# The last two experts of a Trainium2 mixture-of-experts kernel: both gate/up products first, then both down products, and the root of the last norm on ScalarE

## The chip, the cores and the metric

The kernel runs on one core of one Trainium2 chip. The metric is the device time of one execution in microseconds (us), as the median of three runs. Engines are called by their short names: PE (TensorE: matmuls and the loading of their stationary operand), ACT (ScalarE), DVE (VectorE), POOL (GpSimd) and SP (SyncE, which here only issues transfers). PSUM is the memory that PE writes; it has 8 banks of 128 x 512 float32.

## The reference

The program is one layer of a hybrid encoder on 256 tokens (and 16 learned meta tokens) of width 2048: RMSNorm, an input projection, an RG-LRU group and a differential-attention group, an output projection, and then a mixture of 16 SwiGLU experts. What matters here is its end:

```python
y = jnp.zeros_like(xt)
for e in range(N_EXPERTS):                       # 16 experts, d_expert 512
    he = jax.nn.silu(xt @ w_gate[e]) * (xt @ w_up[e])
    y = y + gate[:, e:e + 1] * (he @ w_down[e])
...
out = rmsnorm(h, final_norm_g)                   # h = h + y, then the last norm
return out[:, N_META:]
```

Each token goes to two experts of one group, so an expert sees a list of at most 64 tokens at a time here.

## The kernel before

**Units.** The experts are worked off as units k = 0 to 15. A unit gathers its (up to) 64 tokens into `x_t`, multiplies them with gate and up, turns the result, applies SwiGLU, multiplies with down, and spreads the 64 rows back over the 256 tokens with a 0/1 matrix `back`, which DVE makes from the unit's token list (`turn_back_list`). `A` = 14 and `B` = 15 are the last two units. The 12 weight tiles of a unit have 1 MB each: 8 of gate and up (`HID_PAIRS`), 4 of down (`FC`). The last unit's down tiles come as 8 halves of 512 KB. SP issues them in the order that `number(k, j)` gives, into 14 slots; a slot is loaded again once `pair_used` says that PE is done with it. `number` is also what PE uses to find a tile.

**On PE.** `hidden(..., j, ...)` is one of 8 steps of gate/up (8 matmuls in the profile), and needs both tiles of its pair (j even and j + 1). `turn` transposes the copied result (4). `down(f)` is one of 4 steps of down (8 matmuls in the profile). The last unit has `half_down(f, b)` instead: half b of the columns, 4 matmuls, into bank 0 (b = 0) or 7 (b = 1). `sums` (4 matmuls) spreads a quarter of the result over 128 tokens: two banks, from the high part `y_hi` and the low part `y_lo`. There are four `sums` a unit, and each is followed on DVE by an `add` that scales with the gate and adds to `h_res`. `SUMS` says into which pair of banks each goes.

**On ACT and DVE.** For a unit ACT copies the gate/up result to SBUF (`gu_sb`) and takes the tanh of the turned gate half (`hidden_out`), then copies the down result to `y_hi` (`y_high`). DVE makes `h_f` from tanh and products (`swiglu`) and the rest `y_lo` (`y_low`, and `last_rest` for a half of the last unit). All engines run their own instructions in program order and wait for each other with semaphores, so the order in the code is the order in time.

**The end before.** PE runs `unit_hidden(A)`, then steps 0 to 3 of B's gate/up with A's `turn` behind step 1, then A's four `down`, then B's steps 4 to 7 with one of A's `sums` behind each, then B's `turn`, `half_down` of all four f for b = 0, and those of b = 1 mixed with B's `sums`. The weight tiles are ordered to match: B's gate/up 0 to 3, A's down, B's gate/up 4 to 7, B's down.

**The last norm.** A row of `h_res` is complete after four adds of B. ACT squares and sums each half row (`Square` with an accumulated sum, `y_sq`), DVE turns the first half's sum into a mean part (`y_mean`), DVE `mean(t)` adds the second (`y_ms`), POOL raises it to the power -0.5 (`y_rstd`, line 630), and then DVE writes three of the four output pieces (`whole`, line 1376) and ACT the fourth (line 882, `scaled`). SP stores (0,0), (1,0), (0,1), (1,1) in this order, 512 KB each.

The functions that the change touches, with the lines that the profile names:

Of the kernel before, what the change touches and what calls it, by code (L numbers as in the profile page):

```python
# [7 lines left out]
P = 128  # L8
D = 2048
# [15 lines left out]
C = 64  # L25
# [113 lines left out]
def build(nc, x, meta_tokens, norm1_g, w_in, conv_w, conv_b, gate_a_w, gate_a_b, gate_x_w, gate_x_b,  # L139
# [3 lines left out]
    with ExitStack() as ctx:  # L143
# [108 lines left out]
        sel = small("sel", [P, NT, QUAD, 2, C], F32R)  # L252
        sel_x = small("sel_x", [P, NT, 1, 2, C], F32R)
        rt = small("rt", [P, 20, NT, NE])
# [19 lines left out]
        def turned_parts(bank):  # L274
# [53 lines left out]
        fgain_spread, fgain_out, y_half, y_mean, scaled = (sem("fgain_spread"), sem("fgain_out"), sem("y_half"),  # L328
                                                           sem("y_mean"), sem("scaled"))
# [66 lines left out]
        SUMS = {A: (5, 1, 5, 1), B: (5, 1, 3, 5)}  # L396
# [145 lines left out]
        def _(eng):  # L542
# [84 lines left out]

            for t in range(NT):
                eng.wait_ge(y_ms, t + 1)
                eng.tensor_tensor(stat[:, YRS + t:YRS + t + 1], stat[:, YRS + t:YRS + t + 1], stat[:, NH:NH + 1], ALU.pow)\  # L630
                   .then_inc(y_rstd, 1)

        @block.scalar
        def _(eng):
# [209 lines left out]
            for k in range(B):  # L844
# [30 lines left out]
            for m in range(4):  # L875
# [3 lines left out]
                               ACT.Square, accum_out=stat[:, YSQ + 2 * t + i:YSQ + 2 * t + i + 1]).then_inc(y_sq, 1)  # L879
            eng.wait_ge(y_rstd, 2)  # L880
# [5 lines left out]
        def _(eng):  # L886
# [428 lines left out]
            for k in range(B):  # L1315
# [27 lines left out]
                if u == QUAD - 1 and g + 2 < QUADS:  # L1343
                    eng.wait_ge(S.x_gathered, GROUPS * (g + 2))
                    select_quad(g + 2)
            y_low(S, A)
            for m in range(4):
                add(S, A, m, A, m // 2, m % 2, SUMS[A][m])
            swiglu(S, B, 2, h_f2)
            turn_back_list(S, B, QUADS - 1, tok[:, (QUADS - 1) % 2, QUAD - 1, 0:1])  # L1350
# [5 lines left out]
            last_rest(0)  # L1356
            for m in range(4):
                if m == 2:
                    last_rest(1)
                add(S, B, m, B, m % 2, m // 2, SUMS[B][m])  # L1360
                if m > 1:
                    t = m - 2
# [4 lines left out]
            def mean(t):  # L1367
# [545 lines left out]
```

## Time and profile before

| | us |
|---|---|
| median of 3 runs (lowest to highest) | 888.95 (888.75 to 890.22) |
| profiled execution, its time | 888.56 |
| profiled execution, its span on the core | 886.8 |
| PE busy in the span | 841.4 |
| DVE, ACT, POOL busy | 401.1, 276.4, 46.4 |
| last tile of the last unit landed | 862.7 |
| last matmul starts | 873.6 |
| last `add` ends | 876.1 |

The span runs from the first to the last instruction of the profiled execution; its time is 1.76 us more. A time in a row below is counted from the start of the span. The granted clock of PE is given as a share of full speed: 1.00 is 2.4 GHz, 0.50 is 1.2 GHz.

### The profile page before, as it was taken

To read this page: it belongs to the slowest core of one execution; us is meant where nothing else is said; L and a number is where in the kernel's file an instruction comes from. 1 tells how busy PE (TensorE), PEld (TensorE's weight loads), DVE (VectorE), ACT (ScalarE), POOL (GpSimd) and SP (SyncE) were. 2 spreads that over 40 slices of the span, in tenths; PEclk is the share of its full clock that TensorE was granted. 3 is DMA by queue.
4 is the path that set the end of the run, shared out by engine and by line. 5 is a ranking of instruction groups with operands and counts; after the bars stand their busy time and mean duration, and the time that the engine had idled before them with its cause. 6 is when DMAs were issued, how large, how long until landed. Compare 5 with 4: busy or idle time off the path is not lost.

```text
span 886.8 us, 12352 instructions
## 1 busy us (share of the span) xinstructions
PE 841.4 (95%) x4981; PEld 553.5 (62%) x4981; DVE 401.1 (45%) x602; ACT 276.4 (31%) x447; POOL 46.4 (5%) x81
## 2 busy tenths in 40 slices
PE   7999999999999999999999999999999998889973
PEld 7999999999999888886544344443443333323321
DVE  6855555567778755554123222232222312221135
ACT  5444444446787644423111011110111101001103
POOL 4000000001232200000000000000000000000000
PEclk8999999999999999999999999999999999999997
DMA  9555555566656389567999999999999999999972
GB/s 253 150 144 142 142 143 145 149 183 169 190 162 188 124 316 360 191 254 299 357 401 421 422 421 419 422 420 421 421 421 421 422 421 422 421 422 420 422 300 96
DMA packets 128815, 266.42 MB, mean 300 GB/s; under 512 B 9618, under 2 KB 93683, under 8 KB 104435
## 3 DMA queue, kind: packets, MB, share of 16 engines
q1 hardware_dynamic: 128594, 265.76, 80.1%
q8 instruction: 31, 0.51, 0.2%
q14 instruction: 12, 0.10, 0.0%
q10 hardware_dynamic: 178, 0.05, 0.0%
HBM read 263.69 MB, written 2.10 MB: 300 GB/s over the span
## 4 chain that ended last, share of the span: by engine, by line
PE 77%; DMA 17%; DVE 2%; ACT 1%; SPq 1%; issue 0%; POOL 0%; DVEq 0%; ACTq 0%
PE ps L1696 19%; DMA w_slot<-in_exp_w_up 16%; PE ps L1412 9%; PE ps L1413 9%; PE ps L1417 9%; PE ps L1713 8%; PE ps L1587 6%; PE ps L1723 3%; PE ps L1594 3%; PE ps L1669 2%; DMA raw<-in_w_in 1%; PE ps L1490 1%; PE ps L1840 1%; PE ps L1659 1%; SPq L478 1%; PE ps L1468 1%
## 5 line engine op out<-in xcount | busy, mean ns | idle before, releaser
L1696 PE MATMUL ps<-w_slot,x_t 128*64 128x512 f32 x1024 | 242.1, 603 | 12.9 <-DMA w_slot<-in_exp_w_up 12.9
L1412 PE MATMUL ps<-xt_hi,w_hi 128*128 128x272 f32 (+1 forms) x640 | 163.8, 290 | 2.1 <-DVE xt_lo L920 2.1
L1696 PEld LDWEIGHTS ps<-w_slot,x_t 128*64 128x64 f32 x1024 | 76.9, 136 | 138.6 <-issue 137.8
L1413 PE MATMUL ps<-xt_lo,w_hi 128*128 128x272 f32 (+1 forms) x640 | 160.3, 286 | 0.0
L1235 DVE SCALAR_TENSOR_TENSOR h_res<-ps,gates,h_res 128x1024 f32<-128x1024 f32 x64 | 82.1, 1284 | 152.4 <-PE ps L1723 152.4
L908 DVE TENSOR_TENSOR w_lo<-raw,w_hi 128x2048 fp32r<-128x2048 f32 x56 | 127.8, 2286 | 41.5 <-ACT w_hi L653 41.5
L653 ACT ACTIVATE w_hi<-raw 128x2048 fp32r<-128x2048 f32 x56 | 107.2, 1915 | 92.1 <-DMA raw<-in_w_in 51.9
L1412 PEld LDWEIGHTS ps<-xt_hi,w_hi 128*128 128x128 f32 x640 | 120.9, 189 | 5.6 <-issue 5.2
L1413 PEld LDWEIGHTS ps<-xt_lo,w_hi 128*128 128x128 f32 x640 | 120.8, 189 | 0.3
L1713 PE MATMUL ps<-w_slot,h_f 128*64 128x512 f32 x480 | 108.6, 604 | 8.1 <-DVE h_f L1244 8.1
L833 ACT ACTIVATE gu_sb<-ps,tok 128x512 f32<-128x512 f32 x16 | 11.0, 690 | 252.0 <-PE ps L1696 252.0
L1417 PE MATMUL ps<-xt_hi,w_lo 128*128 128x272 f32 (+1 forms) x640 | 87.7, 285 | 0.0
L1417 PEld LDWEIGHTS ps<-xt_hi,w_lo 128*128 128x128 f32 x640 | 82.3, 189 | 0.0
L1713 PEld LDWEIGHTS ps<-w_slot,h_f 128*64 128x64 f32 x480 | 40.6, 138 | 66.5 <-issue 55.2
L1228 DVE TENSOR_TENSOR y_lo<-ps,y_hi 128x1024 fp32r<-128x1024 f32 x15 | 18.3, 1223 | 103.0 <-ACT y_hi L827 103.0
L1587 PE MATMUL ps<-w_hi,mix_hi 128*128 128x512 f32 x128 | 50.1, 392 | 0.0
L1587 PE MATMUL ps<-w_hi,mix_lo 128*128 128x512 f32 x128 | 49.9, 390 | 0.0
L827 ACT ACTIVATE y_hi<-ps 128x1024 fp32r<-128x1024 f32 x15 | 15.4, 1024 | 108.1 <-PE ps L1713 108.1
L1723 PEld LDWEIGHTS ps<-y_hi,back 64*128 64x128 f32 x128 | 12.0, 184 | 53.5 <-issue 29.2
L1723 PE MATMUL ps<-y_hi,back 64*128 64x512 f32 x128 | 32.2, 499 | 1.4 <-DVE y_lo L1353 1.4
L1594 PE MATMUL ps<-w_lo,mix_hi 128*128 128x512 f32 x128 | 32.2, 392 | 0.0
L811 ACT ACTIVATE x_t<-ps,g2pc 128x256 f32<-128x256 f32 x64 | 25.5, 479 | 19.5 <-PE ps L1669 19.2
(244 smaller groups left out, 774.9 us busy)
## 6 DMA issues: line engine op xcount, KB each, us to landing
w_slot<-in_exp_w_gate SPq DMA_DIRECT2D x64, 1024.0 KB, 22.6
w_slot<-in_exp_w_up SPq DMA_DIRECT2D x64, 1024.0 KB, 24.1
w_slot<-in_exp_w_down SPq DMA_DIRECT2D x60, 1024.0 KB, 22.2
raw<-in_w_in SPq DMA_DIRECT2D x40, 1024.0 KB, 5.7
raw<-in_w_out SPq DMA_DIRECT2D x16, 1024.0 KB, 5.0
w_slot<-in_exp_w_down SPq DMA_DIRECT2D x8, 512.0 KB, 16.3
h_res<-in_x SPq DMA_DIRECT2D x2, 1024.0 KB, 6.3
out<-yout SPq DMA_DIRECT2D x4, 512.0 KB, 4.5
```

Of the source, the lines that this page charges most:

```text
L653: eng.activation(w_hi[s][:, :, :], raw[s][:, :, :], ACT.Copy).then_inc(hi_ready, 1)
L811: eng.activation(x_row(g, kc), ps[:, (1, 7)[n % 2], j * QUAD * C:(j + 1) * QUAD * C].rearrange("p (u s) -> p u s", u=QUAD), ACT.Copy, scal ...
L908: eng.tensor_tensor(w_lo[s][:, :, :], raw[s][:, :, :], w_hi[s][:, :, :].bitcast(F32), ALU.subtract)\
L1235: return eng.scalar_tensor_tensor(out=h, in0=ps[:, bank:bank + 2, :], scalar=gates[:, t, ds(e, 1)], in1=h, op0=ALU.mult, op1=ALU.add).then ...
L1412: eng.matmul(o, w_hi[s][:, k, :], act_hi[:, k, t0:], start=(k == 0), stop=False, skip_group_check=True)
L1413: eng.matmul(o, w_hi[s][:, k, :], act_lo[:, k, t0:], start=False, stop=False, skip_group_check=True)
L1417: return eng.matmul(ps[:, acc, 0:act_hi.shape[2] - t0], w_lo[s][:, k, :], act_hi[:, k, t0:], start=False, stop=(k == KC - 1), skip_group_c ...
L1587: eng.matmul(ps[:, OUT_BANKS[b % 2][t], :], mix[:, c, t * P:(t + 1) * P], w, start=(j + cc + k == 0), stop=False, skip_group_check=True)
L1594: return eng.matmul(ps[:, OUT_BANKS[b % 2][t], :], mix_hi[:, c, t * P:(t + 1) * P], w, start=False, stop=(j == 3 and cc == 3), skip_group_ ...
L1696: ins = eng.matmul(ps[side * C:(side + 1) * C, bank, :], x(2 * j + c), w_slot[slots[side]][:, half, c * F:(c + 1) * F], start=(j + c == 0) ...
L1713: ins = eng.matmul(ps[side * C:(side + 1) * C, banks[b], :], h_f[:, f, :], w_slot[slot][:, side, b * F:(b + 1) * F], start=(f == 0), stop= ...
L1723: ins = eng.matmul(ps[:, bank + side, :], back[rows, t * P:(t + 1) * P], y[rows, i, :], start=(y is y_hi), stop=(y is y_lo))
```

## The change

It has five edits, all at the end of the program.

1. The order of the last weight tiles (`number`): the 8 gate/up tiles of B now come before the 4 down tiles of A. Before, A's down stood between B's gate/up 0 to 3 and 4 to 7.
2. PE's order in `last_two` follows: all 8 gate/up steps of B, then A's down with B's `turn` behind its first step, then the two halves of B's down. A's four `sums` now lie between B's `half_down` steps.
3. The banks of the sums: A's go to (5,6), (1,2), (3,4), (5,6) and B's to (1,2), (3,4), (5,6), (1,2).
4. B's token matrix gets a buffer of its own, `back_b`, on the place of `sel` (which is dead once the last tokens are gathered). DVE writes it right behind A's SwiGLU.
5. The last norm: ACT takes the square root (one `Sqrt` with scale and bias, which also does what `mean(t)` did), and DVE the reciprocal (`root_out`); POOL no longer takes part. An extra `Sqrt` of one column stands on ACT behind B's tanh, which puts the table load there. On ACT B's `hidden_out` now stands ahead of A's `y_high`.

```diff
         def number(k, j):
-            if k < A or j < HID_PAIRS and k == A:
+            if k < A:
                 return PAIRS * k + j
-            if k == A:
-                return PAIRS * A + HID_PAIRS + HID_PAIRS // 2 + j - HID_PAIRS
-            return PAIRS * A + HID_PAIRS + j + (0 if j < HID_PAIRS // 2 else FC)
+            if j < HID_PAIRS:
+                return PAIRS * A + HID_PAIRS * (k - A) + j
+            return PAIRS * A + 2 * HID_PAIRS + FC * (k - A) + j - HID_PAIRS
...
-        SUMS = {A: (5, 1, 5, 1), B: (5, 1, 3, 5)}
+        SUMS = {A: (5, 1, 3, 5), B: (1, 3, 5, 1)}
...
# ACT
+            hidden_out(S, B, tok[:, (QUADS - 1) % 2, QUAD - 1, 1:2], QUADS, 7, 2)
+            eng.activation(stat[:, 93:94], stat[:, NH:NH + 1], ACT.Sqrt, scale=-1.0).then_inc(sqrt_set, 1)
             y_high(S, A)
-            hidden_out(S, B, tok[:, (QUADS - 1) % 2, QUAD - 1, 1:2], QUADS, 7, 2)
...
+                if i == 1:
+                    eng.wait_ge(y_sq, m + 1)
+                    eng.wait_ge(y_mean, t + 1)
+                    eng.activation(stat[:, YRS + t:YRS + t + 1], stat[:, YSQ + 2 * t + 1:YSQ + 2 * t + 2], ACT.Sqrt,
+                                   bias=stat[:, YMS + t:YMS + t + 1], scale=1.0 / D).then_inc(y_ms, 1)
...
# DVE
+            eng.tensor_scalar(back_b[:, :], tok_no[:, :], tok[:, (QUADS - 1) % 2, QUAD - 1, 0:1], None, ALU.is_equal)\
+               .then_inc(S.back_ready, 1)
+            swiglu(S, B, 2, h_f2)
             y_low(S, A)
...
             for m in range(4):
-                if m == 2:
+                if m == 1:
                     last_rest(1)
                 add(S, B, m, B, m % 2, m // 2, SUMS[B][m])
...
+            def root_out(t):
+                eng.wait_ge(y_ms, t + 1)
+                eng.reciprocal(stat[:, YRS + t:YRS + t + 1], stat[:, YRS + t:YRS + t + 1]).then_inc(y_rstd, 1)
...
-            mean(0)
             eng.wait_ge(y_sq, 2)
             eng.tensor_tensor(yout[:, 1, 0:D // 2], h_res[:, 1, 0:D // 2], fgain[:, 0:D // 2], ALU.mult).then_inc(y_mean, 1)
-            mean(1)
+            root_out(0)
             eng.wait_ge(y_rstd, 1)
             whole(0, 0)
             whole(0, 1)
+            root_out(1)
             eng.wait_ge(y_rstd, 2)
             whole(1, 1)
...
# PE, last_two
+                eng.wait_ge(S.h_ready, A + 1)
+                for f in range(FC):
+                    n = number(A, HID_PAIRS + f)
+                    arrived(n)
+                    down(S, f, n % SLOTS)
+                    if f == 0:
+                        turn(S, B, 2)
                 eng.wait_ge(S.h_ready, B + 1)
...
+                half_down(0, 0)
+                half_down(1, 0)
+                sums_a(0)
+                sums_a(1)
+                sums_a(2)
+                half_down(2, 0)
+                half_down(3, 0).then_inc(y_half, 1)
+                sums_a(3)
                 half_down(0, 1)
                 half_down(1, 1)
-                last_sums(0)
+                sums_b(0)
                 half_down(2, 1)
-                last_sums(1)
                 half_down(3, 1).then_inc(S.pair_used, FC)
-                last_sums(2)
-                last_sums(3)
+                for m in range(1, 4):
+                    sums_b(m)
```

**PE, from the fourth step of B's gate/up.** Before, A's down (h_f) comes next, then B's gate/up steps (x_t) with A's sums (y_hi, y_lo, back) between them; a name in brackets is a semaphore that the instruction waits for, and `slot_in` is a weight tile's arrival:

```order
L1713 MATMUL ps<-w_slot_101,h_f 64x512 [waits slot_in1]
L1713 MATMUL ps<-w_slot_101,h_f 64x512 x3
L1696 MATMUL ps<-w_slot_102,x_t 64x512 [waits slot_in3,slot_in2]
L1696 MATMUL ps<-w_slot_102,x_t 64x512
L1696 MATMUL ps<-w_slot_103,x_t 64x512 x2
L1723 MATMUL ps<-y_hi,back 128x512 [waits added_s,back_ready_s,y_lo_ready_s]
L1723 MATMUL ps<-y_hi,back 128x512
L1723 MATMUL ps<-y_lo,back 128x512 x2
L1696 MATMUL ps<-w_slot_102,x_t 64x512 x2
L1696 MATMUL ps<-w_slot_103,x_t 64x512 x2
```

With the change the same slots 0 and 1 hold the last gate/up tiles of B, and slots 2 to 5 the down tiles of A, with B's turn (gu_sb) behind the first:

```order
L1699 MATMUL ps<-w_slot_100,x_t 64x512 [waits slot_in1,slot_in0]
L1699 MATMUL ps<-w_slot_100,x_t 64x512
L1699 MATMUL ps<-w_slot_101,x_t 64x512 x2
L1699 MATMUL ps<-w_slot_100,x_t 64x512 x2
L1699 MATMUL ps<-w_slot_101,x_t 64x512 x2
L1716 MATMUL ps<-w_slot_102,h_f 64x512 [waits slot_in2,h_ready_s]
L1716 MATMUL ps<-w_slot_102,h_f 64x512 x3
L1709 MATMUL ps<-ident,gu_sb 128x128 [waits gu_copied_s]
L1709 MATMUL ps<-ident,gu_sb 128x128 x3
L1716 MATMUL ps<-w_slot_103,h_f 64x512 [waits slot_in3]
L1716 MATMUL ps<-w_slot_103,h_f 64x512 x3
```

B's turn and gate/up have moved ahead of A's down, so what follows B's turn on ACT and DVE has three `down` steps beside it.

**PE, where B's down begins.** Before (w_slot_106 to 109 hold the four down tiles, h_f_151 is B's activation), B's turn waits for A's last add and stands right ahead of B's down:

```order
L1723 MATMUL ps<-y_hi,back 128x512 [waits added_s]
L1723 MATMUL ps<-y_hi,back 128x512
L1723 MATMUL ps<-y_lo,back 128x512 x2
L1706 MATMUL ps<-ident,gu_sb 128x128 [waits gu_copied_s,added_s]
L1706 MATMUL ps<-ident,gu_sb 128x128 x3
L1840 MATMUL ps<-w_slot_106,h_f_151 64x512 [waits slot_in6,h_ready_s]
L1840 MATMUL ps<-w_slot_106,h_f_151 64x512
L1840 MATMUL ps<-w_slot_107,h_f_151 64x512 [waits slot_in7]
L1840 MATMUL ps<-w_slot_107,h_f_151 64x512
```

With the change two steps of B's down (h_f_152 is the same buffer) stand ahead of the wait for A's `y_lo`, and three of A's sums follow in a row:

```order
L1835 MATMUL ps<-w_slot_106,h_f_152 64x512 [waits slot_in6,h_ready_s]
L1835 MATMUL ps<-w_slot_106,h_f_152 64x512
L1835 MATMUL ps<-w_slot_107,h_f_152 64x512 [waits slot_in7]
L1835 MATMUL ps<-w_slot_107,h_f_152 64x512
L1726 MATMUL ps<-y_hi,back 128x512 [waits back_ready_s,y_lo_ready_s]
L1726 MATMUL ps<-y_hi,back 128x512
L1726 MATMUL ps<-y_lo,back 128x512 x2
L1726 MATMUL ps<-y_hi,back 128x512 x2
L1726 MATMUL ps<-y_lo,back 128x512 x2
L1726 MATMUL ps<-y_hi,back 128x512 x2
L1726 MATMUL ps<-y_lo,back 128x512 x2
```

The turn is gone from this place, and only the first of A's three sums has a wait.

**DVE, behind the last add.** Before, the mean parts (stat, 1 column each) stand around the product of one output piece with the gain (yout<-h_res,fgain), and all three `whole` follow:

```order
L1370 SCALAR_TENSOR_TENSOR stat<-stat 128x1 [waits y_sq,y_mean,added_s,fgain_out]
L1383 TENSOR_TENSOR yout<-h_res,fgain 128x1024 [waits y_sq]
L1370 SCALAR_TENSOR_TENSOR stat<-stat 128x1 [waits y_mean,y_sq]
L1376 SCALAR_TENSOR_TENSOR yout<-h_res,stat,fgain 128x1024 [waits y_rstd]
L1376 SCALAR_TENSOR_TENSOR yout<-h_res,stat,fgain 128x1024
L1376 SCALAR_TENSOR_TENSOR yout<-h_res,stat,fgain 128x1024 [waits y_rstd]
```

With the change:

```order
L1385 TENSOR_TENSOR yout<-h_res,fgain 128x1024 [waits y_sq,added_s,fgain_out]
L1375 RECIPROCAL stat<-stat 128x1 [waits y_ms]
L1379 SCALAR_TENSOR_TENSOR yout<-h_res,stat,fgain 128x1024 [waits y_rstd]
L1379 SCALAR_TENSOR_TENSOR yout<-h_res,stat,fgain 128x1024
L1375 RECIPROCAL stat<-stat 128x1 [waits y_ms]
L1379 SCALAR_TENSOR_TENSOR yout<-h_res,stat,fgain 128x1024 [waits y_rstd]
```

The reciprocal of the second row (t = 1), for which ACT's output piece waits, now stands behind two `whole`.

## Rows read from the trace of the kernel before

**Rows 1.** The page: span, and busy time of the engines
```profile
span 886.8 us, 12352 instructions
PE 841.4 (95%) x4981; PEld 553.5 (62%) x4981; DVE 401.1 (45%) x602; ACT 276.4 (31%) x447; POOL 46.4 (5%) x81
```

**Rows 2.** The chain that ended last, in order: start us, us, what
```profile
819.98 27.26 DMA w_slot<-in_exp_w_up
...
847.38 3.36 PE ps L1696 x8
...
851.62 1.87 PE ps L1696 x8
853.49 0.66 PE ps L1723 x4
...
859.27 1.30 DVE h_res L1235
...
860.61 0.67 PE ps L1706 x4
...
862.65 5.37 PE ps L1840 x24
...
868.68 1.01 PE ps L1840 x4
...
872.79 0.75 PE ps L1723 x4
```

**Rows 3.** Timeline 748 to 848: start, us, engine, ..., [idle before <-releaser]
```profile
748.03 3.68 PE L1696 MATMUL ps<-w_slot,x_t 128*64 128x512 f32 x16 [1.34 <-DMA w_slot<-in_exp_w_up]
...
837.50 7.09 PE L1713 MATMUL ps<-w_slot,h_f 128*64 128x512 f32 x32
...
844.62 1.02 ACT L827 ACTIVATE y_hi<-ps 128x1024 fp32r<-128x1024 f32 x1 [10.12 <-PE ps L1713]
845.68 1.23 DVE L1228 TENSOR_TENSOR y_lo<-ps,y_hi 128x1024 fp32r<-128x1024 f32 x1 [10.27 <-ACT y_hi L827]
847.38 3.36 PE L1696 MATMUL ps<-w_slot,x_t 128*64 128x512 f32 x8 [2.79 <-DMA w_slot<-in_exp_w_up]
```

**Rows 4.** Windows: stretch, us, PE/PEld/DVE/ACT/POOL busy, PEclk, DMA share, GB/s
```profile
848.00:849.00 1.00, 1.00 (x6) 0.46 (x4) 0.00 (x0) 0.00 (x0) 0.00 (x0) 0.50 1.01 397
851.00:852.00 1.00, 1.00 (x6) 0.37 (x6) 0.33 (x1) 0.00 (x0) 0.00 (x0) 0.92 1.04 385
```

**Rows 5.** Line 524, the last issue of a down half: issue, landing
```profile
L524 SPq DMA_DIRECT2D w_slot<-in_exp_w_down x1: 614/614/614, 851.4 to 851.4; - x1
...
DMA to landing us min/median/max: 11.3/11.3/11.3
```

**Rows 6.** Timeline 871 to 880, and line 529 (the four stores)
```profile
871.41 0.60 ACT L874 ACTIVATE y_hi<-ps 128x512 fp32r<-128x512 f32 x1 [4.46 <-PE ps L1840]
...
872.04 0.69 DVE L1353 TENSOR_TENSOR y_lo<-ps,y_hi 128x512 fp32r<-128x512 f32 x1 [0.36 <-ACT y_hi L874]
...
874.82 1.28 DVE L1235 SCALAR_TENSOR_TENSOR h_res<-ps,gates,h_res 128x1024 f32<-128x1024 f32 x1
...
876.32 1.22 DVE L1383 TENSOR_TENSOR yout<-h_res,fgain 128x1024 f32<-128x1024 f32 x1
876.48 2.00 POOL L630 TENSOR_TENSOR stat<-stat 128x1 f32<-128x1 f32 x2 [480.80 <-DVE stat L1370]
...
877.99 3.68 DVE L1376 SCALAR_TENSOR_TENSOR yout<-h_res,stat,fgain 128x1024 f32<-128x1024 f32 x3 [0.38 <-POOL stat L630]
878.51 1.15 ACT L882 ACTIVATE yout<-yout,stat 128x1024 f32<-128x1024 f32 x1 [1.23 <-POOL stat L630]
...
L529 SPq DMA_DIRECT2D out<-yout x4: 360/452/504, 879.3 to 881.7; - x4
...
DMA to landing us min/median/max: 2.7/4.5/4.7
```

**Rows 7.** Groups by line: a table load on ACT, a small reciprocal on DVE
```profile
L769 ACT ACT_TABLE_LOAD x8 | 10.3, 1283 | 0.1
...
L1265 DVE RECIPROCAL stat<-rt 128x2 f32<-128x2 f32 x1 | 0.2, 166 | 0.0
```

More of the change, by code:

```diff
@@ L251, in build @@
         g2pc = small("g2pc", [P, KC])
-        sel = small("sel", [P, NT, QUAD, 2, C], F32R)
+        sel, SEL_AT, _ = place("sel", [P, NT, QUAD, 2, C], F32R)
         sel_x = small("sel_x", [P, NT, 1, 2, C], F32R)
+        back_b = place("back_b", [P, TX], F32R, SEL_AT)[0]
         rt = small("rt", [P, 20, NT, NE])
@@ L625, in _ @@
                .then_inc(h_rstd, 1)
[L628 to L631, printed above, removed]
         @block.scalar
@@ L1345, in _ @@
                     select_quad(g + 2)
+            eng.wait_ge(S.x_gathered, QUADS * GROUPS)
+            eng.tensor_scalar(back_b[:, :], tok_no[:, :], tok[:, (QUADS - 1) % 2, QUAD - 1, 0:1], None, ALU.is_equal)\
+               .then_inc(S.back_ready, 1)
+            swiglu(S, B, 2, h_f2)
             y_low(S, A)
[L1347 to L1350, printed above, removed]
             def last_rest(i):
@@ L1354, in last_rest @@
                    .then_inc(S.y_lo_ready, 1)
-            last_rest(0)
             for m in range(4):
-                if m == 2:
+                if m == 3:
+                    last_rest(0)
+                add(S, A, m, A, m // 2, m % 2, SUMS[A][m])
+            for m in range(4):
+                if m == 1:
                     last_rest(1)
                 add(S, B, m, B, m % 2, m // 2, SUMS[B][m])
-                if m > 1:
-                    t = m - 2
+                if m > 0 and m < 3:
+                    t = m - 1
                     eng.wait_ge(y_sq, t + 1)
@@ L1716, in down, with sums @@
                 ins.then_inc(U.pair_used, 1)
-            def sums(t, i, bank):
+            def sums(t, i, bank, back=back):
                 for y in (y_hi, y_lo):
@@ L1809, in last_two @@
                     n = number(B, j - j % 2)
-                    if j == HID_PAIRS // 2:
-                        eng.wait_ge(S.h_ready, A + 1)
-                        for f in range(FC):
-                            m = number(A, HID_PAIRS + f)
-                            arrived(m)
-                            down(S, f, m % SLOTS)
                     if j % 2 == 0:
@@ L1843, in half_down, with sums_a, sums_b @@
                     return ins
-                def last_sums(m):
+                def sums_a(m):
+                    if m == 0:
+                        eng.wait_ge(S.y_lo_ready, A + 1)
+                        eng.wait_ge(S.back_ready, A + 1)
+                    if m == 3:
+                        eng.wait_ge(S.added, 4 * A + 1)
+                    sums(m // 2, m % 2, SUMS[A][m]).then_inc(S.combined, 1)
+                def sums_b(m):
                     i, t = m // 2, m % 2
@@ L1849, in last_sums @@
                         eng.wait_ge(S.back_ready, B + 1)
-                    if m == 3:
-                        eng.wait_ge(S.added, 4 * B + 1)
-                    sums(t, i, SUMS[B][m]).then_inc(S.combined, 1)
-                for f in range(FC):
-                    ins = half_down(f, 0)
-                ins.then_inc(y_half, 1)
+                    eng.wait_ge(S.added, (4 * A + 2, 4 * A + 3, 4 * A + 4, 4 * B + 1)[m])
+                    sums(t, i, SUMS[B][m], back_b).then_inc(S.combined, 1)
+                half_down(0, 0)
[6 more added lines that the diff above has]
+                sums_a(3)
                 half_down(0, 1)
                 half_down(1, 1)
-                last_sums(0)
+                sums_b(0)
                 half_down(2, 1)
-                last_sums(1)
                 half_down(3, 1).then_inc(S.pair_used, FC)
-                last_sums(2)
-                last_sums(3)
+                for m in range(1, 4):
+                    sums_b(m)
             def finish():
```

19 lines of the change are left out of this document (2 added, 17 removed).

## The prediction

> **What bounds the kernel now.** I read the page first: PE is busy for 841.4 of 886.8 us [rows 1]. That number alone decides nothing here, since the edits touch only the last 50 us. So I read the chain that ended last from its end backwards, then the timeline around each place where it leaves PE.
>
> Up to 847.24 us the weight stream leads. The second tile of B's pair 4/5 was issued at 819.98 and landed 27.26 us later, and PE stood still for 2.79 us for it [rows 2, 3]. From there the chain lies on PE, with two detours. After B's gate/up it goes through A's last add (859.27, 1.30 us), B's turn (860.61) and B's tanh and SwiGLU, until B's down starts at 862.65 [rows 2]. After the last down half it goes through `y_hi` and `y_lo` (871.41 to 872.73) to the last sums at 872.79 [rows 2, 6]. Then come the adds, the norm and the stores, from 876.10 (the last add) to 886.8 [rows 1, 6].
>
> The reader is to see how much of 837.50 to 873.99 PE does not use at full speed:
> - 2.79 us waiting for the pair [rows 3];
> - the half clock behind it: 848 to 849 runs at 0.50, and by 851 to 852 it is back at 0.92 [rows 4]. 847.38 to 851.62 holds one gate/up step and one `sums`, which take 1.87 + 0.66 = 2.53 us at full clock, but took 4.24: 1.7 us lost [rows 2];
> - 859.25 (0.66 for the sums of A behind 858.59) to 862.65 less the turn's 0.67 us: 2.7 us [rows 2];
> - 871.39 to 872.79: 1.4 us [rows 2, 6].
> Together 8.6 us.
>
> **The stream does not change.** Tiles keep their sizes and number, and SP's waits are on the count of tiles used, which grows as before until 837.5. A 1 MB tile takes 2.5 us at the 418 GB/s or so of this stretch (estimate; rows 4 show 397 and 385 for the smaller pieces). So only the meaning of the tiles changes. In the stream's order, the tile that lands at 847.24 is now A's second down tile. B's last gate/up tile is two earlier: 842.25. A's down tiles land at 844.75, 847.24, 849.7 and 852.2. The eight halves of B's down follow up to 851.4 + 11.3 = 862.7 [rows 5], 1.31 us apart ((862.7 - 852.2) / 8): 853.5, 854.8, 856.1, 857.4 for b = 0, and 858.8 to 862.7 for b = 1.
>
> **PE's new walk.** All durations are those of before; two gate/up steps take 3.68 us [rows 3], a `down` step 7.09 / 4 = 1.77 [rows 3], a `half_down` 5.37 / 6 = 0.90, or 1.01 when it follows sums, a `sums` 0.66 [rows 2].
> - PE is free at 837.50 as before [rows 3]. Steps 4 and 5 end at 841.2. The next pair is complete at 842.25, so PE starts at 842.4 (the chain shows 0.14 us between landing and start, 847.24 to 847.38) and ends B's gate/up at 846.1. It ended at 858.6 before.
> - A's down: step 0 to 847.85, B's turn to 848.5, step 1 to 850.3, step 2 to 852.1; step 3 waits for its tile, 852.35 to 854.1.
> - B's tanh and SwiGLU need 1.37 us behind the turn (861.28 to 862.65 [rows 2]), so they are done at 849.9, beside A's down. This detour costs nothing now. Its cover is 4.2 us. The table load on ACT, 1.28 us [rows 7], lies behind the tanh and ahead of `y_high`, which cannot start before 854.1: also hidden, with 3.7 us to spare.
> - What is late next is A's own `y_hi` and `y_lo`: from the end of down to the end of `y_lo` 844.59 to 846.91, 2.3 us [rows 3]. Before, they lay in the wait for the tile. Now sums of A can begin at 856.5. Two `half_down` cover until 855.9; 0.6 us is idle.
> - The three pairs of banks let A's first three sums follow without a wait for an add; (3,4), which held A's down result, is free once `y_lo` is made, and the sums wait for that anyway. So this edit costs nothing; with two pairs the third sums would wait for the first add, 857.2 to 858.5.
> - Three sums to 858.5, two halves (1.9) to 860.4, A's fourth sums to 861.1, two halves to 863.0, B's first sums to 863.6, two halves to 865.5. The halves have all landed (the last at 862.7, needed at 864.6). B's second sums to 866.2. `y_hi` and `y_lo` of the second half take 0.60 + 0.69 and the steps between them, 1.4 us as before [rows 6]: ready at 866.9. Sums 3 and 4 end at 868.2.
> Before, the last matmul ended at 872.79 + 0.75 + another sums behind it, about 874.0. PE gains 5.8 us: of the 8.6 us, 1.2 + 0.25 + 0.6 + 0.7 = 2.75 us stay.
>
> **DVE.** A's adds start at 857.2 and, with `last_rest(0)` between, end at 863.0; B's first goes 863.6 to 864.9. `last_rest(1)` then meets a free DVE and ends at 866.85. Three adds of 1.28 us follow back to back [rows 6], since the sums come at 0.66: the last ends at 870.7. Before two adds followed `last_rest(1)`, now three, so 0.4 us of PE's gain goes: 876.1 to 870.7 is **-5.4 us**. The move of B's `back` to its own buffer has 12 us of cover.
>
> **The norm and the stores.** Behind the last add DVE multiplies with the gain, 1.22 us, to 872.0 [rows 6]. ACT's square of row 0 and its root run beside this. A `Sqrt` of one column with a bias has no row: it costs something between nothing and the 1.15 us of a 1024-column ACTIVATE [rows 6], and at either end it is done before DVE asks. I take 0.2. Then the reciprocal (0.17 for two columns [rows 7], with its hand-over 0.25) and the first `whole` at 872.25, 1.55 us behind the last add. Before it was 1.89 (877.99 - 876.10), with POOL's power between: 0.35 us gained. But the second reciprocal stands behind two `whole` (3.68 / 3 = 1.23 each): it is done at 874.9, so ACT's piece runs 874.9 to 876.05, 5.35 us behind the last add where it was 3.56. SP stores (1,0) ahead of (0,1), so three stores start at 876.05, and only the first goes early. Four stores took 886.4 - 879.3 = 7.1 us, the first 2.7, each further one 1.47 [rows 6]. Three take 2.7 + 2 x 1.47 = 5.6: 881.7, and 0.4 to the end of the span: 882.1. From last add to end: 11.4 us against 10.7: **+0.7 us**.
>
> **Sum.** -5.4 + 0.7 = -4.7 us on the span: 886.8 to 882.1. The profiled execution took 888.56, 1.76 more than its span: 883.9 with the change. The median of the runs is 0.39 above it, so I forecast 888.95 - 4.7 = 884.25, say 884.3.
>
> **Rivals.**
> 1. *The clock falls once more.* PE stands still four times in the new walk, 1.2 us at most. For it: a stall of 2.79 us was followed by half clock [rows 3, 4]. Against it: after a stall of 1.34 us at 746.7 PE ran 16 gate/up matmuls in 3.68 us, full speed [rows 3]. One fall costs 1.7 us, or 1.45 in the stretch before 854, where 0.25 us of waiting takes up part. 885.9.
> 2. *The clock stays low over the last sums and halves, and the kernel is slower.* Between 854 and 868 eight halves and eight sums run with gaps of 0.6 and 0.7 us. At half clock a gate/up step took 3.36 for 1.87 us, 1.8 times, and a `sums` 0.88 for 0.66. Halves would cost 7.2 x 0.8 = 5.8 us more, sums 1.8 us: 884.3 + 7.6 = 891.9. It decides from about 4.7 us on, that is if some five eighths of this work runs low. Against it: the one fall here was made good by 852 [rows 4], with PE busy. The Trainium skill speaks for this rival: TensorE: Matmul & The Clock Gate, section "HAM oscillation", says that groups of matmuls with waits for data between them can be throttled anew at each group. The stall of 1.34 us [rows 3] disagrees with this for short waits.
> 3. *The root's set-up is not hidden, or A's `y_high` comes late behind B's work on ACT.* One table load is 1.28 us [rows 7]: 885.6. Against it: 3.7 us of cover.
> 4. *The stream decides, and the gain is hidden.* If its end came later by x, the last half down (needed 864.6, landed 862.7) would take up 1.9 us of it; A's last down tile (852.2) takes up none. It would have to slip by 4 us for no change, around 888. The order of issues is the same, so nothing speaks for it but that descriptors of gate/up and down could move at other speeds.
>
> **How the numbers follow.** The sum within 0.9 us (steps of 0.1 to 0.3 us at some ten hand-overs) has 0.64; a larger gain 0.08 (ACT's piece and stores ending sooner: if the stores cost as before, 883.6; if PE's gaps vanish, another 1 us). Rival 1 has 0.16, rival 3 0.05, rival 4 0.03, rival 2 0.04. The range 883.0 to 886.2 leaves out 0.1 to 0.2: rivals 2 and 4, two falls of the clock, and the far end of the larger gain. A change under 0.2% (1.8 us) is about what a measurement of this kernel can't tell from none. Faster by more (below 887.2): 0.91; within it: 0.05; slower: 0.04.
>
> **What would show it.** In the profile after: a stall of about 1.2 us ahead of B's last pair near 842; the chain through DMA until about 852, not 847; no wait between B's turn and B's down; PE's clock 1.00 from 840 to 868; sums of A in a row at 856.5; the last matmul near 868.2, the last add near 870.7, the first `whole` 1.55 us behind it; three stores close together at 876. If the clock shows 0.50 between 842 and 868, rival 1 or 2 holds. If the last add comes at 870.7 but the end is not 11.4 us behind it, the stores were mis-sized. If A's last down tile lands later than 852.5, the stream has moved.

## The result, and the profile after

| | before | changed |
|---|---|---|
| median of 4 runs of each, us (lowest to highest) | 888.85 (887.62 to 890.22) | 882.42 (881.65 to 883.08) |
| ratio of the times, 95% interval | | 0.9923 [0.9894, 0.9952] |
| profiled execution, time / span | 888.56 / 886.8 | 881.65 / 879.8 |
| issue of the gain row on SP, in the profiled execution | 778.07 | 776.07 |
| from that issue to the end of the span | 108.7 | 103.7 |

The change makes the kernel faster, by 6.4 us in this pairing (0.5 to 1.1% by the interval), where 4.7 was forecast; the median lies 0.6 us below the low end of the range.

The last two lines of the table are a ruler that the rest needs. SP issues the load of the gain row (`fgain_row`) once, in the middle of the weight stream and far ahead of anything that the change moves. Where it lies tells how early the stream is in an execution; what is behind it tells what the edits do.

The page after, first lines (they answer to [rows 1]):

```profile
span 879.8 us, 12355 instructions
PE 840.0 (95%) x4981; PEld 553.2 (63%) x4981; DVE 401.0 (46%) x602; ACT 278.5 (32%) x451; POOL 44.4 (5%) x79
```

PE is busy 1.4 us less and the span is 7.0 us shorter, so most of the difference is time in which PE stood still. The timeline of PE shows where (start, us, engine, line, ..., [idle before <-releaser]; it answers to [rows 2, 3]):

```profile
840.45 3.67 PE L1699 MATMUL ps<-w_slot,x_t 128*64 128x512 f32 x16 [1.19 <-DMA w_slot<-in_exp_w_up]
843.90 1.94 PE L1716 MATMUL ps<-w_slot,h_f 128*64 128x512 f32 x8
845.77 0.66 PE L1709 MATMUL ps<-ident,gu_sb 128*128 128x128 f32 x4
846.35 3.70 PE L1716 MATMUL ps<-w_slot,h_f 128*64 128x512 f32 x16
850.35 1.94 PE L1716 MATMUL ps<-w_slot,h_f 128*64 128x512 f32 x8 [0.29 <-DMA w_slot<-in_exp_w_down]
852.12 2.02 PE L1835 MATMUL ps<-w_slot,h_f 128*64 128x512 f32 x8
854.68 0.50 PE L1726 MATMUL ps<-y_hi,back 64*128 64x512 f32 x2 [0.54 <-DVE y_lo L1230]
...
856.28 1.94 PE L1835 MATMUL ps<-w_slot,h_f 128*64 128x512 f32 x8
...
863.21 0.50 PE L1726 MATMUL ps<-y_hi,back_b 64*128 64x512 f32 x2
...
864.70 0.50 PE L1726 MATMUL ps<-y_hi,back_b 64*128 64x512 f32 x2 [0.76 <-DVE y_lo L1356]
...
865.50 0.40 PE L1726 MATMUL ps<-y_lo,back_b 64*128 64x512 f32 x2
```

The reader is to see the four waits that were to stay, and no other: 1.19 + 0.29 + 0.54 + 0.76 = 2.78 us (2.75 forecast). Gone are the wait of 2.79 us in the middle of the gate/up of B and the 2.7 us around the turn of B. B's tanh and SwiGLU and the table load lie beside A's down (timelines of ACT and DVE, [rows 7] has the same load before):

```profile
846.46 0.38 ACT L831 ACTIVATE th<-ps 128x256 f32<-128x256 f32 x1 [1.55 <-PE ps L1709]
846.86 1.28 ACT L864 ACT_TABLE_LOAD   x1
848.15 0.20 ACT L864 ACTIVATE stat<-stat 128x1 f32<-128x1 f32 x1
852.35 1.02 ACT L823 ACTIVATE y_hi<-ps 128x1024 fp32r<-128x1024 f32 x1 [3.99 <-PE ps L1716]
```
```profile
847.33 0.42 DVE L1246 SCALAR_TENSOR_TENSOR h_f<-gu_t,ps 128x256 f32<-128x256 f32 x1
```

B's `h_f` is ready at 847.75, 4.4 us ahead of its first use at 852.12. The windows of 1 us that answer to [rows 4] show full clock where the kernel before ran at half (columns as there, PEclk the third from the end):

```profile
848.00:849.00 1.00, 1.00 (x7) 0.41 (x6) 0.00 (x0) 0.35 (x2) 0.00 (x0) 1.00 1.03 399
851.00:852.00 1.00, 1.00 (x7) 0.32 (x4) 0.00 (x0) 0.00 (x0) 0.00 (x0) 1.00 1.05 385
```

The last half of down was issued at 849.5 and took 11.4 us (11.3 in [rows 5]): landed at 860.9, 84.8 us behind the gain row, before 84.6. Behind the marker the stream is the same in these two profiles. The tail, on DVE, ACT and SP (answers to [rows 6]):

```profile
867.12 1.28 DVE L1237 SCALAR_TENSOR_TENSOR h_res<-ps,gates,h_res 128x1024 f32<-128x1024 f32 x1
868.49 1.22 DVE L1385 TENSOR_TENSOR yout<-h_res,fgain 128x1024 f32<-128x1024 f32 x1
869.63 0.15 DVE L1375 RECIPROCAL stat<-stat 128x1 f32<-128x1 f32 x1
869.83 2.48 DVE L1379 SCALAR_TENSOR_TENSOR yout<-h_res,stat,fgain 128x1024 f32<-128x1024 f32 x2
872.22 0.15 DVE L1375 RECIPROCAL stat<-stat 128x1 f32<-128x1 f32 x1
```
```profile
868.31 0.29 ACT L880 ACTIVATE stat<-stat 128x1 f32<-128x1 f32 x1
...
872.41 1.15 ACT L884 ACTIVATE yout<-yout,stat 128x1024 f32<-128x1024 f32 x1 [2.44 <-DVE stat L1375]
```
```profile
L530 SPq DMA_DIRECT2D out<-yout x4: 337/348/562, 871.1 to 874.7; - x4
...
DMA to landing us min/median/max: 2.6/3.5/4.7
```

The last add ends at 868.40 and the span 11.4 us later, as forecast. What does not fit is the place of the whole: every step is some 2 us earlier on the clock of the span than the forecast had it (the last pair starts at 840.45 for 842.4, the last add ends at 868.40 for 870.7). That shift is already there at the gain row, and before it, on tiles that no edit touches. The same wait of PE, in the timelines of before [rows 3] and of the changed kernel:

```profile
746.02 3.67 PE L1699 MATMUL ps<-w_slot,x_t 128*64 128x512 f32 x16 [0.32 <-DMA w_slot<-in_exp_w_up]
```

It started at 748.03 before and starts at 746.02 now, 2.0 us earlier. PE's starts in the two profiles lie 0.2 us apart at 652 us, 1.0 apart at 692, and 2.0 here, where PE waits for a weight tile for 0.32 us and not for 1.34.

### The profile page after: what moved, and what is told of

The parts are those of the page before. It is cut to its first block and busy times, and to the rows that moved or that the text cites. A ratio compares the mean times of both kernels' runs of the same rounds, so it can differ in the third digit from the quotient of the medians.

```text
span 879.8 us, 12355 instructions
## 1 busy us (share of the span) xinstructions
PE 840.0 (95%) x4981; PEld 553.2 (63%) x4981; DVE 401.0 (46%) x602; ACT 278.5 (32%) x451; POOL 44.4 (5%) x79
## 5 line engine op out<-in xcount | busy, mean ns | idle before, releaser
L1716 PE MATMUL ps<-w_slot,h_f 128*64 128x512 f32 x480 | 110.9, 612 | 8.4 <-DVE h_f L1246 8.1
L823 ACT ACTIVATE y_hi<-ps 128x1024 fp32r<-128x1024 f32 x15 | 15.4, 1024 | 103.8 <-PE ps L1716 103.8
L1726 PE MATMUL ps<-y_hi,back 64*128 64x512 f32 x120 | 29.8, 493 | 0.5 <-DVE y_lo L1230 0.5
```

The source lines that it names most:

```text
L1716: ins = eng.matmul(ps[side * C:(side + 1) * C, banks[b], :], h_f[:, f, :], w_slot[slot][:, side, b * F:(b + 1) * F], start=(f == 0), stop= ...
L1726: ins = eng.matmul(ps[:, bank + side, :], back[rows, t * P:(t + 1) * P], y[rows, i, :], start=(y is y_hi), stop=(y is y_lo))
```

## The experiments

**Theory 1**: the arrival of the weight stream varies from one execution to the next whatever the kernel, and the edits are worth what lies behind the gain row. **Theory 2**: the change itself brings the stream forward by 2 us. A second question came with the first profiles: is the half clock behind the long wait, 1.7 us in the sum, a fixed part of the kernel before? Each median below stands beside 31 runs (the first four experiments) or 29 runs (the next four) of the kernel before on the same chip; the last four are one execution each.

### The two kernels again

No edit.

> The kernel before, unchanged, once more. In the profiles the changed kernel gained 7.0 us, of which 1.9 to 2.0 us lie ahead of the first edited instruction: the gain row of the last norm is issued at 778.07 in the one and at 776.07 in the other, with the same work on every engine until then. Theory 1 (chance in the weight stream): this marker moves from one execution to the next, between some 776 and 779, whatever the kernel; the time is 888 to 889.5, runs spread over 2 us or more. Theory 2 (the change moves the stream, by its code or its buffers): the marker is at 778.1 within 0.3, as in the other execution of this kernel.

> The changed kernel, unchanged, once more. Theory 1 (chance): marker anywhere between 776 and 779; from the marker to the end of the span the same 103.7 us as in its first profile within 0.5; over five runs a gain of 4.7 to 6 us against the kernel before, since the walk of the prediction is right and the rest was chance. Theory 2: marker 776.1 within 0.3, gain 6.4 to 7 us.

| | median | before beside it | ratio, interval | gain row | to the end |
|---|---|---|---|---|---|
| before again | 888.15 | 889.42 | 1.0003 [0.9978, 1.0027] | 778.49 | 107.2 |
| changed again | 883.49 | 889.42 | 0.9940 [0.9921, 0.9958] | 778.24 | 103.8 |

The changed kernel now has its gain row at 778.24 where it had 776.07, with 103.8 us behind it as against 103.7. So theory 2 falls: with the stream about where the forecast had it, the profiled execution takes 883.83 us. The median of the 12 runs, 883.49, lies within the range. The kernel before took 1.5 us less behind its gain row than in its first profile, though it waited longer for the pair. Its timeline of PE:

```profile
847.87 1.94 PE L1696 MATMUL ps<-w_slot,x_t 128*64 128x512 f32 x8 [3.12 <-DMA w_slot<-in_exp_w_up]
```

A wait of 3.12 us, and the step behind it runs at full clock; in [rows 3] a wait of 2.79 us was followed by 3.36 us for the same step. The length of the wait alone does not decide whether the clock falls.

### The root on POOL (edit 5 undone)

```diff
+            for t in range(NT):
+                eng.wait_ge(y_ms, t + 1)
+                eng.tensor_tensor(stat[:, YRS + t:YRS + t + 1], stat[:, YRS + t:YRS + t + 1], stat[:, NH:NH + 1], ALU.pow)\
+                   .then_inc(y_rstd, 1)
...
-                    eng.activation(stat[:, YRS + t:YRS + t + 1], stat[:, YSQ + 2 * t + 1:YSQ + 2 * t + 2], ACT.Sqrt,
-                                   bias=stat[:, YMS + t:YMS + t + 1], scale=1.0 / D).then_inc(y_ms, 1)
...
+            mean(0)
...
-            root_out(0)
+            mean(1)
...
-            root_out(1)
```

> The changed kernel with its fifth edit undone: POOL takes the power of the last norm again, DVE forms both means, no Sqrt and no table load on ACT. By the prediction's sum this edit costs 0.7 us, since the second reciprocal stands behind two output pieces and three stores leave together: so from the last add to the end 10.7 us where the changed kernel has 11.4, and a time 0.7 us below the changed kernel's. Rival: the edit gains, by the 0.35 us by which the first output piece comes earlier behind the last add, and the stores overlap anyway: 0.35 us above the changed kernel's time.

Measured: median 882.88, ratio 0.9940 [0.9919, 0.9962]; gain row 780.60, 103.1 us to the end, last add to end 10.7. Its DVE and SP:

```profile
871.74 1.27 DVE L1236 SCALAR_TENSOR_TENSOR h_res<-ps,gates,h_res 128x1024 f32<-128x1024 f32 x1
...
874.87 3.68 DVE L1381 SCALAR_TENSOR_TENSOR yout<-h_res,stat,fgain 128x1024 f32<-128x1024 f32 x3 [0.39 <-POOL stat L631]
```
```profile
876.18 2.89 SPq L530 DMA_DIRECT2D out<-yout  x4
```

The first `whole` starts 1.86 us behind the last add (1.43 with the root on ACT), yet the end comes 0.7 us sooner, because the four stores leave within 2.89 us and not 4.10. In the medians 0.7 us cannot be told apart (882.88 and 883.49 with overlapping intervals); behind the gain row it can. The same profile has the latest gain row but one of all, with the changed order of tiles.

### The second reciprocal behind the first `whole`

```diff
             whole(0, 0)
+            root_out(1)
             whole(0, 1)
-            root_out(1)
             eng.wait_ge(y_rstd, 2)
             whole(1, 1)
```

> The changed kernel, but the second row's reciprocal stands behind the first output piece on DVE, not behind the second. If the late second root is what makes the tail 11.4 us long, ACT's piece starts 1.2 us earlier, the four stores are spread over 2.6 us as their pieces come, and the end is 1.1 us earlier (last add to end 10.3 us). If the stores' own transfer decides from the first issue on, nothing moves, within 0.3 us.

Measured: median 881.85, ratio 0.9929 [0.9904, 0.9955]; gain row 777.96, 102.5 us to the end, last add to end 10.3. DVE:

```profile
871.66 1.28 DVE L1379 SCALAR_TENSOR_TENSOR yout<-h_res,stat,fgain 128x1024 f32<-128x1024 f32 x1
872.86 0.16 DVE L1375 RECIPROCAL stat<-stat 128x1 f32<-128x1 f32 x1
872.93 2.46 DVE L1379 SCALAR_TENSOR_TENSOR yout<-h_res,stat,fgain 128x1024 f32<-128x1024 f32 x2
```

The tail is 1.1 us shorter than the changed kernel's, and 0.4 us shorter than the 10.7 with the root on POOL. So the +0.7 us was the place of that one instruction of 0.15 us, not the move of the root, which is worth 0.4 us by itself. Its median is the lowest of all versions, though its interval overlaps that of the changed kernel; the 102.5 us behind the gain row tell the two apart.

### Edit 5 alone

The kernel before with edit 5 and nothing else; its core, against the kernel before:

```diff
+            eng.activation(stat[:, 93:94], stat[:, NH:NH + 1], ACT.Sqrt, scale=-1.0).then_inc(sqrt_set, 1)
...
+                    eng.activation(stat[:, YRS + t:YRS + t + 1], stat[:, YSQ + 2 * t + 1:YSQ + 2 * t + 2], ACT.Sqrt,
+                                   bias=stat[:, YMS + t:YMS + t + 1], scale=1.0 / D).then_inc(y_ms, 1)
...
-            mean(1)
+            root_out(0)
...
             whole(0, 1)
+            root_out(1)
```

> The kernel before with edit 5 alone: root on ACT and reciprocal on DVE, the order of tiles, PE and banks as before. Times of a whole run carry the chance of the weight stream, so the judge is the time from the issue of the gain row on SP to the end of the span (107.2 us in the undisturbed profile of the kernel before, 108.7 in the one with a fall of the clock). By the sum of the prediction edit 5 costs 0.7 us: 107.9 us from that issue (109.4 with a fall of the clock), 11.4 us from the end of the last add to the end, and a median of about 889. The rival, that it is a gain of its own because the first whole starts 0.35 us earlier, gives 106.9 us, 10.3 us behind the last add and a median of about 888.

Measured: median 890.72 beside 887.68, ratio 1.0025 [1.0008, 1.0043]; gain row 780.97, 109.4 us to the end, last add to end 11.4. Its PE:

```profile
850.32 3.49 PE L1695 MATMUL ps<-w_slot,x_t 128*64 128x512 f32 x8 [3.12 <-DMA w_slot<-in_exp_w_up]
```

The clock fell (3.49 us for a step of 1.94), and 109.4 is the number given for that case. The tail of 11.4 us, for 10.7 before, is the 0.7 us of the sum. Edit 5 alone is a loss, but over whole runs a larger one: the interval is 0.7 to 3.8 us, with 0.7 at its lower end. The rest goes with the clock: 9 of these 12 runs have a mean granted clock of 0.985 or less, and only 10 of the 29 runs of the kernel before beside them. That edit 5 brings this about is not shown. The gain row at 780.97, in the old order of tiles, is the latest seen.

### Two pairs of banks for the sums

```diff
-        SUMS = {A: (5, 1, 3, 5), B: (1, 3, 5, 1)}
+        SUMS = {A: (5, 1, 5, 1), B: (5, 1, 5, 1)}
...
-                    if m == 3:
-                        eng.wait_ge(S.added, 4 * A + 1)
+                    if m > 1:
+                        eng.wait_ge(S.added, 4 * A + m - 1)
...
-                    eng.wait_ge(S.added, (4 * A + 2, 4 * A + 3, 4 * A + 4, 4 * B + 1)[m])
+                    eng.wait_ge(S.added, (4 * A + 3, 4 * A + 4, 4 * B + 1, 4 * B + 2)[m])
```

> The changed kernel with edit 3 undone in its meaning: all eight sums go into two pairs of banks in turn, (5,6) and (1,2), so that every sum from the third on waits for the add two before it. By the sum A's third sums wait for A's first add: PE stands still for about 0.6 to 1.1 us more ahead of them, and from the issue of the gain row to the end it takes 104.3 to 104.9 us where the changed kernel took 103.7 and 103.8; median 883.0 + 0.6 to 1.1, about 884. The rival, that the third pair changes nothing because DVE sets the pace of the adds anyway, gives 103.75 and the same time as the changed kernel.

Measured: median 884.65, ratio 0.9962 [0.9941, 0.9982]; 104.9 us to the end (881.9 less 776.97). PE:

```profile
857.74 0.50 PE L1726 MATMUL ps<-y_hi,back 64*128 64x512 f32 x2 [0.92 <-DVE h_res L1237]
...
868.11 0.50 PE L1726 MATMUL ps<-y_hi,back_b 64*128 64x512 f32 x2 [0.55 <-DVE h_res L1237]
```

A's third sums wait 0.92 us for the first add, and B's fourth 0.55 for its second. 1.1 us of the gain hang on the third pair of banks (104.9 for 103.8).

### B's turn behind A's whole down

```diff
                     down(S, f, n % SLOTS)
-                    if f == 0:
-                        turn(S, B, 2)
+                turn(S, B, 2)
                 eng.wait_ge(S.h_ready, B + 1)
```

> The changed kernel with B's turn behind A's fourth down step instead of its first: the detour over B's tanh and SwiGLU, which lay beside A's down, now stands on the path, and on ACT and DVE it stands ahead of A's y_hi and y_lo. The turn ends about 852.8 on the changed kernel's clock, B's SwiGLU is ready 1.4 us later, the first half down starts 2.0 us later than before, and with the table load of 1.28 us ahead of y_hi the first sums of A come 2.8 us later. Expected: 2.0 to 2.8 us more from the issue of the gain row to the end, 105.8 to 106.6 us, median about 885.5. The rival, that the gain came from the order of the tiles alone and the turn's place is hidden by the wait for tiles, gives 103.75 and no change.

Measured: median 886.04, ratio 0.9970 [0.9951, 0.9988]; 106.5 us to the end (884.6 less 778.11), 2.7 more than the changed kernel. PE:

```profile
854.63 0.66 PE L1709 MATMUL ps<-ident,gu_sb 128*128 128x128 f32 x4
856.67 1.94 PE L1834 MATMUL ps<-w_slot,h_f 128*64 128x512 f32 x8 [1.38 <-DVE h_f L1246]
859.45 0.50 PE L1726 MATMUL ps<-y_hi,back 64*128 64x512 f32 x2 [0.84 <-DVE y_lo L1230]
```

The 1.4 us between the turn and B's down of [rows 2] are back, and since `y_hi` now stands behind the table load on ACT, the wait for `y_lo` grows as well. So 2.7 us of the gain are this cover, the table load's included, of the 5.0 by which the first two profiles differ behind the gain row.

### Three half down steps ahead of A's sums

```diff
                 half_down(1, 0)
+                half_down(2, 0)
                 sums_a(0)
                 sums_a(1)
                 sums_a(2)
-                half_down(2, 0)
```

(on top of the version with the early root)

> The changed kernel with the second reciprocal behind the first whole (as in the version with the early root, 102.5 us from the issue of the gain row to the end), and with three half down steps instead of two ahead of A's first sums, so that the 0.55 us in which PE waits for A's y_lo are filled. Expected 0.5 us less: 102.0 us, no idle time of PE ahead of the first sums of A, median about 881.3. The rival, that the next wait takes it up (the third half's tile, or DVE, whose first add then starts later), gives 102.5 and the same time as with the early root alone.

Measured: median 882.27, ratio 0.9936 [0.9913, 0.9960]; 102.5 us to the end, as without it. PE:

```profile
855.77 1.08 PE L1835 MATMUL ps<-w_slot,h_f 128*64 128x512 f32 x4 [0.26 <-DMA w_slot<-in_exp_w_down]
856.78 0.50 PE L1726 MATMUL ps<-y_hi,back 64*128 64x512 f32 x2
```

The expected 0.5 us did not come; the rival holds. 0.26 us went to a new wait for the third half's tile, and two halves apart take 1.01 us each from start to start where two in a row take 1.86 together, 0.16 more. From the first half down to A's fourth sums it was 5.90 us (853.48 to 859.38), 0.12 less than the 6.02 with the early root alone, and that is too little to show at the end.

### One execution each, for the clock and the stream

No edit: twice the kernel before (889.90 and 891.12 us), twice the changed one (883.85 and 884.34 us); a run of the kernel before on the same chip took 891.84.

> The kernel before, unchanged, one more profiled execution. If the fall of the clock behind the long wait for B's pair 4/5 is chance, it is there in some executions and not in others: 108.7 to 109 us from the issue of the gain row to the end with it (that gate/up step then takes 3.4 us), 107.2 without (1.94 us). If the place of the gain row is chance too, it is issued anywhere from 776 to 781 us.

> The same again: 107.2 or 108.7 us from the issue of the gain row to the end, by whether the clock falls behind the wait, and that issue anywhere from 776 to 781 us.

> The changed kernel, unchanged, one more profiled execution: 103.7 us from the issue of the gain row to the end with no fall of the clock behind its waits of 1.2 us or less (a theory by which waits of 0.3 to 1.2 us let the clock fall by chance as those of 2.8 to 3.1 do gives 105.2 to 105.4 in some executions), and that issue anywhere from 776 to 781 us, not earlier than in the kernel before.

> The same again: 103.7 us from the issue of the gain row to the end without a fall of the clock, and that issue anywhere from 776 to 781 us.

| profiled execution | gain row | to the end | step behind the wait for the pair | 24 matmuls of B's down |
|---|---|---|---|---|
| before | 778.07 | 108.7 | 3.36 | 5.37 |
| before again | 778.49 | 107.2 | 1.94 | 5.37 |
| before, third execution | 777.98 | 110.1 | 2.54 | 6.88 |
| before, fourth execution | 776.17 | 113.2 | 3.19 | 8.22 |
| edit 5 alone | 780.97 | 109.4 | 3.49 | 5.37 |
| changed | 776.07 | 103.7 | | |
| changed, three more executions | 778.24, 778.16, 778.77 | 103.8, 103.8, 103.8 | | |

The fourth execution answers both questions at once: in the kernel before the gain row also comes at 776.17, and the clock falls twice. Its PE:

```profile
842.01 1.94 PE L1713 MATMUL ps<-w_slot,h_f 128*64 128x512 f32 x8 [1.11 <-DMA w_slot<-in_exp_w_down]
847.09 3.19 PE L1696 MATMUL ps<-w_slot,x_t 128*64 128x512 f32 x8 [3.13 <-DMA w_slot<-in_exp_w_up]
...
860.31 0.66 PE L1706 MATMUL ps<-ident,gu_sb 128*128 128x128 f32 x4 [1.38 <-DVE h_res L1235]
862.35 8.22 PE L1840 MATMUL ps<-w_slot,h_f 128*64 128x512 f32 x24 [1.39 <-DVE h_f L1244]
```

and windows of the same execution (PEclk the third from the end):

```profile
848.00:849.00 1.00, 1.00 (x4) 0.31 (x2) 0.00 (x0) 0.00 (x0) 0.00 (x0) 0.50 1.07 418
...
863.00:865.00 2.00, 2.00 (x8) 0.50 (x6) 0.00 (x0) 0.00 (x0) 0.00 (x0) 0.50 0.00 0
865.00:867.00 2.00, 2.00 (x8) 0.67 (x6) 0.00 (x0) 0.00 (x0) 0.00 (x0) 0.50 0.00 0
```

The first two thirds of B's down run at 1.2 GHz here: the clock falls around the second of the two short waits beside the turn of B (0.65 from 861 to 862) and is back by 868, and the 24 matmuls take 8.22 us for 5.37. The third execution has the same at 863 to 865, for a shorter time. The 108.7 to 109 us given for an execution with a fall are exceeded in both. Of the 113.2 us some 1.6 are the stream's (the pair starts 70.9 us behind the gain row, 69.3 or 69.4 in the other four). With the old order the clock fell behind the pair in four of five profiled executions, and behind the turn in two. In the changed kernel it was 1.00 from 840 to 866 in all four. Rival 1, a clock that falls once more in the new walk, did not come.

The Trainium skill says in "TensorE: Matmul & The Clock Gate", section "HAM oscillation", that groups of matmuls with waits for data between them can be throttled anew at each group. The third and fourth executions agree with it, in the kernel before (6.88 and 8.22 us for 5.37); the second, with no fall behind its 3.12 us, does not. The forecast had weighed it as a danger of the changed kernel alone.

The place of the gain row has a second cause, and it lies far ahead of every edit. Behind the router's product PE runs a filler, `keep_running(12)`: matmuls of the identity with itself, 24 in the profile, while DVE works out which token goes to which expert. The same 24, first in the kernel before, then with edit 5 alone, and a window of the latter:

```profile
395.65 2.92 PE L1395 MATMUL ps<-ident 128*128 128x128 f32 x24
```
```profile
397.57 5.47 PE L1394 MATMUL ps<-ident 128*128 128x128 f32 x24
```
```profile
398.00:400.00 2.00, 2.00 (x11) 2.00 (x11) 1.83 (x8) 0.00 (x0) 0.00 (x0) 0.50 0.98 414
```

The clock fell to 0.50 there in 7 of the 14 profiled executions, and the filler, which is counted in matmuls and not in time, then outlasts DVE's work: with edit 5 alone DVE's results are there at 400.4 and PE goes on at 402.8. The next weight tile was issued 1.5 us later (five times) or 3.1 us later (twice: the two latest gain rows, 780.60 and 780.97). PE had done the same before it in all: the router's 16 small matmuls, behind a wait of 1.0 us. It fell in none of the four of the kernel before, in two of the four of the changed kernel, and in five of the six variants; 14 executions are too few to say whether that is chance. It can't have made the changed kernel look faster, since it only delays. The tile behind the filler is issued between 406.66 and 411.16 us, 4.5 us apart, and from there to the gain row it takes 369.4 to 371.2 us. So what looked like a late stream at the gain row is for the larger part this earlier delay. The 2.0 us between the first two profiles are not that: neither fell there.

Runs without a trace have their mean granted clock on record. Of the 75 runs of the kernel before in the experiments, the 35 at 0.985 or less have a median of 890.43 us, the 40 above it 887.38. The changed kernel's 18 runs show no such step: 883.2 for the 10 at 0.988 or less, 883.6 for the other 8.

## Why the prediction was right and where it was wrong

**The walk of PE: right.** Behind the gain row the first two profiles differ by 5.0 us (4.7 forecast). Counted from it, the last pair starts at 64.4 us (64.3 forecast), A's last down step at 74.3 (74.3), the first sums of A at 78.6 (78.4), the last add ends at 92.3 (92.6). The small rest is mostly one size: three sums in a row take 1.60 us (854.68 to 856.28), not 3 x 0.66, which is what one takes between other work.

**What stays of the lost time: right.** 2.78 us for 2.75, at the four places named.

**The tail: right.** 11.4 us from the last add, +0.7 us, shown by putting the root back (-0.7) and, for its cause, by moving one reciprocal (-1.1). The `Sqrt` took 0.29 us, the reciprocal 0.15; the first `whole` came 1.43 us behind the add (1.55 forecast). That the 11.4 is exact to the tenth is partly luck: ACT's piece ended 5.16 us behind the add (5.35 forecast), and from there to the end it took 6.2 us (6.05).

**Edits 2 and 3: right.** The turn's place is worth 2.7 us and the third pair of banks 1.1 us, by experiment. The table load is hidden in the changed kernel. Edits 1 and 4 were not tried by themselves: that B's matrix in its own buffer costs nothing is read from the trace, where DVE writes it at 833.4 and PE first uses it at 860.67.

**Wrong, and the step that put the time outside the range: "PE is free at 837.50 as before".** The working took the first 837.50 us of one execution as fixed, and the range was made of hand-overs (0.9 us) and clock falls behind that point, with nothing for what comes ahead of it. PE began steps 4 and 5 of B's gate/up, which 837.50 stands for, at 835.60. Of the 2.3 us between the 883.9 forecast for the profiled execution and the 881.65 measured, 2.0 lie ahead of the gain row and 0.3 behind it. The gain row came anywhere from 776.07 to 780.97 in 14 profiled executions, with either order of tiles. In the first measurement the changed kernel's profiled execution was the earliest of them: 776.07 + 103.7 + 1.85 (span to time) = 881.6, as measured. With a gain row at 778.07 the same sum is 883.6, within the range and 0.7 below the forecast. That the other three runs there, 882.24 to 883.08, were early for the same reason is likely but not shown, since only a profiled execution tells its stream. The 12 later runs, with their median of 883.49 within the range, say that part of the miss was the chance of four runs.

**Wrong in part: the 1.7 us of half clock as a constant.** It was counted once, from one profile. Without any fall the change is worth 107.2 - 103.8 = 3.4 us, in the profile of before 5.0, in its third and fourth executions 6.3 and 9.4 (1.6 of it the stream's). So the gain itself has a spread, which the kernel before brings along: its 60 runs beside the experiments lie between 884.07 and 893.22, and the 12 of its second measurement go up to 895.01; the 12 of the changed kernel lie between 881.62 and 884.13. A range should have counted the falls of the clock in the kernel *before* as a gain that may be larger, not only those in the kernel after.

**Open.** Why a weight tile comes a microsecond earlier or later, as in the first two profiles between 652 and 748 us: the throughput is the same in all (420 to 423 GB/s from 820 to 840), and nothing here separates its causes. Why the clock stayed up behind one wait of 3.12 us and fell behind another of 3.12, and why it falls at the router's filler in half of the executions: not settled.

## What to carry to other kernels

Measure a late edit from a marker behind which only the edits differ, here a lone transfer in the stream; a whole-program time carries a chance of several us that hides terms of 0.7 us. A forecast of the whole time needs a term for the part ahead of that marker, from several executions of the kernel before. Give the stall that an edit removes two prices, with and without the clock's fall behind it, and take neither from a single execution. Filler that is counted in matmuls becomes a delay when the clock falls. Behind the last sum the order of the stores' producers counts: a 0.15 us instruction placed behind two long ones cost 1.1 us.

## What the runs showed of the hardware

- Behind waits of 2.71 to 3.13 us the granted clock of TensorE fell to 0.50 in four of five executions of the same order of work, and around the second of two waits of 1.38 us with 0.66 us of work between them in two of five. Behind the changed kernel's waits of 0.29 to 1.30 us in the same stretch it did not in four executions.
- At the router's 24 filler matmuls (395 to 403 us) the granted clock fell to 0.50 in 7 of 14 executions, with PE busy; they took 4.43 to 5.47 us for 2.92.
- At 0.50 the 24 matmuls of B's down took up to 8.22 us for 5.37, with the clock back before their end.
- The saturated stream moves 420 to 423 GB/s from 820 to 840 us in every execution, and yet the same transfer is issued up to 4.9 us earlier or later; 4.5 us of spread are there already at 407 to 411 us.
- A table load and the small `Sqrt` behind it took 1.28 and 0.20 us, with nothing between them; a `Sqrt` of one column with a bias read from memory took 0.29 us.
